# Values of the extra queries: one head per matmul, 64 weight columns on half of the array

**Profiler page.** The page is one execution under the profiler, slowest core; times in us unless marked ns, Lnnn a source line. Parts: engine busy times, 40 slices in busy tenths (PEclk is TensorE's granted clock), DMA queues, the critical chain, the costliest instruction groups (busy, mean ns, idle before and its releaser), DMA issues.

```text
span 403.2 us, 8451 instructions; the slowest of 8 cores (401.1 to 403.2 us)
## 1 busy us (share of the span) xinstructions
PE 397.4 (99%) x3248; PEld 382.4 (95%) x3248; DVE 161.8 (40%) x516; ACT 100.5 (25%) x237; POOL 69.8 (17%) x235
## 2 busy tenths in 40 slices
PE   7999999999999999999999999999999999999997
PEld 7998878889999999999999999899999999999997
DVE  3457887527543333332111245554433333320000
ACT  3123174432132221221000236513322222210000
POOL 1069930000022222222000000000222222220000
PEclk9999999999999999999999999999999999999999
DMA  6999999715989999889999986579998999988600
GB/s 182 315 337 327 238 343 307 272 61 172 321 284 292 280 291 285 290 252 272 271 290 308 310 291 229 170 176 300 319 285 289 294 288 265 282 268 256 232 15 14
DMA packets 31847, 103.56 MB, mean 257 GB/s; under 512 B 4000, under 2 KB 5792, under 8 KB 31680
## 3 DMA queue, kind: packets, MB, share of 16 engines
q1 hardware_dynamic: 29088, 100.09, 79.7%
q10 hardware_dynamic: 2720, 2.94, 2.3%
HBM read 100.37 MB, written 2.90 MB: 256 GB/s over the span
## 4 chain that ended last, share of the span: by engine, by line
PE 95%; DMA 2%; DVE 1%; ACT 0%; SPq 0%; issue 0%; ACTq 0%; DVEq 0%
PE ps L723 87%; DMA w<-in_w 2%; PE ps L800 1%; PE ps L916 1%; PE ps L757 1%; PE ps L855 1%; PE ps L935 1%; PE ps L811 0%; PE ps L901 0%; PE ps L882 0%; DVE z L1252 0%; PE ps L753 0%; DVE rt L1248 0%; PE ps L750 0%; PE ps L779 0%
## 5 line engine op out<-in xcount | busy, mean ns | idle before, releaser
L723 PE MATMUL ps<-h,w 128*128 128x134 f32 (+2 forms) x1824 | 220.6, 282 | 1.4 <-DMA w<-in_w 1.3
L723 PEld LDWEIGHTS ps<-h,w 128*128 128x128 f32 x1824 | 215.4, 190 | 5.1 <-DMA w<-in_w 1.8
L723 PE MATMUL ps<-g,w 128*128 128x134 f32 x704 | 81.0, 277 | 0.0
L723 PEld LDWEIGHTS ps<-g,w 128*128 128x128 f32 x704 | 80.8, 189 | 0.0
L1085 ACT ACTIVATE c_buf<-a_buf,cst 128x136 f32<-128x136 f32 x44 | 22.0, 500 | 84.5 <-DVE a_buf L1180 82.7
L654 POOL COPY state_out<-a_buf 128x4 f32<-128x4 f32 x44 | 8.2, 186 | 199.5 <-DVE a_buf L1180 199.5
L1167 DVE TENSOR_TENSOR x<-x,ps 128x134 f32<-128x134 f32 (+1 forms) x32 | 9.4, 294 | 81.6 <-PE ps L723 81.6
L1179 DVE TENSOR_TENSOR a_buf<-ps,factors 128x4 f32<-128x4 f32 x44 | 7.2, 163 | 78.1 <-PE ps L723 77.6
L723 PEld LDWEIGHTS ps<-z,w 128*128 128x128 f32 x256 | 29.9, 190 | 0.7 <-issue 0.7
L723 PE MATMUL ps<-z,w 128*128 128x136 f32 (+1 forms) x256 | 30.3, 279 | 0.0
L661 POOL TENSOR_TENSOR silu_t<-c_buf,factors 128x130 f32<-128x130 f32 x44 | 18.2, 414 | 67.7 <-ACT c_buf L1091 67.7
(11 more groups left out here) (141 smaller groups left out, 260.2 us busy)
## 6 DMA issues: line engine op xcount, KB each, us to landing
w<-in_w SPq DMA_DIRECT2D x169, 512.0 KB, 5.8
w<-in_w SPq DMA_DIRECT2D x16, 384.0 KB, 5.1
mem_x<-in_mem_t SPq DMA_DIRECT2D x1, 1024.0 KB, 18.6
x<-in_x_t SPq DMA_DIRECT2D x2, 272.0 KB, 4.6
out_y<-x ACTq DMA_DIRECT2D x4, 136.0 KB, 1.8
w<-in_w SPq DMA_DIRECT2D x2, 256.0 KB, 6.2
x_halo<-in_x_halo SPq DMA_DIRECT2D x2, 256.0 KB, 15.8
s_mk<-in_s_mk SPq DMA_DIRECT2D x1, 512.0 KB, 14.1
```

The source lines that it names most:

```text
L723: ins = pe.matmul(unit_out(b), w[:, n % RING, (k - k0) * P:(k - k0 + 1) * P], operand, start=(k0 + i == 0), stop=(k0 + i == end))
```

**Starting point.**

| what | value |
|---|---|
| time, median of 3 (lowest to highest) | 405.67 us (404.92 to 406.23) |
| the profiled execution's own time, and its span on the slowest core | 405.16 us, 403.2 us |
| TensorE matmuls busy | 397.4 us (99%), 3248 records |
| TensorE weight loads busy | 382.4 us (95%), 3248 records |
| VectorE busy | 161.8 us (40%) |
| L882, `mem_ext` values | 16 records, 2.0 us busy |
| L901, `win_ext` values | 16 records, 2.6 us busy (1.1, 0.8 and 0.7) |

**Task.**

```python
# layer 0: sliding-window attention, 12 query heads on 4 key/value heads of 64
p = e / (jnp.sum(e, axis=-1, keepdims=True) + jnp.exp(sink - m))
o = jnp.einsum('...hgqk,...khd->...qhgd', p.astype(v.dtype), v)
# both layers: 4-head cross attention into 256 memory tokens
p = jax.nn.softmax(s, axis=-1)
o = jnp.einsum('nhtm,nmhd->nthd', p.astype(mv.dtype), mv)
```

**Patch.** Each `values` matmul of the extra items becomes two, one for each head, with 64 weight columns instead of 128 and with only that head's probabilities as the moving operand: 4 columns instead of 8 in `mem_ext`, 12 instead of 24 in `win_ext`. The two write the lower and the upper 64 partitions of the same columns of the bank, in turn. The copies of VectorE read the same number of elements, from other columns.

```diff
--- before.py
+++ after.py
@@ -877,29 +877,31 @@
 
                     for t in range(2):
                         for kc in range(2):
-                            probs = pt[:, kc, 64 * t:64 * t + 64].rearrange("p (h n) -> p h n", h=2)[:, :, TS:2 * TS]
-                            out = ps[:, B_VALUE, at + 8 * t:at + 8 * (t + 1)].rearrange("p (h n) -> p h n", h=2)
-                            ins = pe.matmul(out, s_mv[:, l, kc, t * P:(t + 1) * P], probs, start=(kc == 0), stop=(kc == 1))
+                            for half in range(2):
+                                lanes = slice(64 * half, 64 * half + 64)
+                                f0, p0 = (2 * t + half) * HD, 64 * t + 32 * half + TS
+                                ins = pe.matmul(ps[lanes, B_VALUE, at + TS * t:at + TS * (t + 1)],
+                                                s_mv[:, l, kc, f0:f0 + HD], pt[:, kc, p0:p0 + TS],
+                                                start=(kc == 0), stop=(kc == 1))
                     ins.then_inc(valued, 1)
                     return
                 if kind == "win_ext":
 
 
-
-                    ext = [(t, s) for t in range(2) for s in range(2)]
+                    order = [(t, s, half) for t in range(2) for s in range(2) for half in range(2)]
                     j = 3
-                    for t, s in ext:
-                        fs = slice(t * P, (t + 1) * P)
-                        rows = slice(0, P)
+                    for t, s, half in order:
+                        lanes, f0 = slice(64 * half, 64 * half + 64), (2 * t + half) * HD
+                        fs = slice(f0, f0 + HD)
                         if part == 0:
-                            vals, p0 = (v_tok[:, 1, fs], s_v[:, fs])[s], s
+                            vals, rows, p0 = (v_tok[:, 1, fs], s_v[:, fs])[s], slice(0, P), s
                         else:
-                            vals, p0, rows = v_new[0:TS, s, fs], 2 + s, slice(0, TS)
-                        probs = pt[rows, p0, 64 * t:64 * t + 64].rearrange("p (h n) -> p h n", h=2)[:, :, 0:j * TS]
-                        out = ps[:, B_VALUE, at + 16 * j * t:at + 16 * j * (t + 1)]
-                        out = out.rearrange("p (h j s n) -> p s h j n", h=2, j=j, s=2)[:, s]
-                        ins = pe.matmul(out, vals, probs.rearrange("p h (j n) -> p h j n", j=j),
-                                        start=(part, t, s) == (0, 0, 0), stop=(part, t, s) == (1, 1, 1))
+                            vals, rows, p0 = v_new[0:TS, s, fs], slice(0, TS), 2 + s
+                        q0 = 64 * t + 32 * half
+                        probs = pt[rows, p0, q0:q0 + j * TS].rearrange("p (j n) -> p j n", j=j)
+                        out = ps[lanes, B_VALUE, at + 8 * j * t:at + 8 * j * (t + 1)]
+                        out = out.rearrange("p (j s n) -> p s j n", j=j, s=2)[:, s]
+                        ins = pe.matmul(out, vals, probs, start=(part, t, s) == (0, 0, 0), stop=(part, t, s) == (1, 1, 1))
                     if part:
                         ins.then_inc(valued, 1)
                     return
@@ -1359,14 +1361,14 @@
                 elif kind == "mem_ext":
                     for half in range(2):
                         lanes = slice(64 * half, 64 * half + 64)
-                        src = ps[lanes, B_VALUE, at:at + 16].rearrange("p (t h n) -> p h t n", t=2, h=2)[:, half]
+                        src = ps[lanes, B_VALUE, at:at + 2 * TS].rearrange("p (t n) -> p t n", t=2)
                         ins = dve.tensor_copy(z[lanes, XQ:XQ + 2, SAMPLE], src)
                 else:
                     j, t0 = 3, 0
                     for half in range(2):
                         lanes = slice(64 * half, 64 * half + 64)
                         for t in range(2):
-                            at_ = at + 16 * j * t + 8 * j * half
+                            at_ = at + 8 * j * t
                             src = ps[lanes, B_VALUE, at_:at_ + 8 * j].rearrange("p (j n) -> p j n", j=j)
                             ins = dve.tensor_copy(z[lanes, t0 + j * t:t0 + j * t + j, P:T], src)
                 ins.then_inc(output, 1)
```

**After the run.** Run time went down by 0.5%.

The changed kernel takes 403.72 us (median of 22 executions, 402.98 to 405.30), against 405.28 us for the kernel before (median of 22); the ratio is 0.995 with a 95% interval of 0.9937 to 0.9964. That is faster, by 1.5 to 2.6 us; the medians themselves lie 1.56 us apart. Some executions have a disturbed die and are much longer at a lower granted clock; the ratios and the times of the experiments leave them out, which are one of the kernel before (460.19 us; without it the median is 405.26), three of twelve with the two halves in turn, and three of four with the memory values eight times over, one half after the other.

The account below looks back on a forecast made before the run. The prediction took TensorE as the bound. The changed matmuls would go from 3.76 to about 4.0 us, 0.2 us more (-0.3 to +0.8), giving 405.8 us with a range of 404.7 to 407.2 us.

Parts of the forecast that it names:

- TensorE is the bound and that the change acts straight on the end: Whole chain: TensorE is 95% of the chain that ended last, so what the changed matmuls cost or save goes into the time.
- weight loads and not moving columns set the pace of the extra values: Extra items' value matmuls: with only 8 or 24 moving columns, weight loads set the pace, 121 ns at 128 columns, 54 at 64.
- 64 passes at 54 to 71 ns, 3.5 to 4.5 us: Changed value matmuls, both layers: 64 half-wide passes replace 32 and take about 4.0 us, against 3.76 us before.
- The 54 ns: Low price per half-wide pass: 8 loads of 64 columns in 0.43 us, and 16 passes on halves in 0.87 us.
- The upper end, 71 ns: High price per half-wide pass, from the scores of the extra queries: 10 passes alternating between halves in 0.71 us.
- The 0.97 us for layer 1 before: Layer 1's part of the 3.76 us that the value matmuls were taken to cost before the change.
- the sum for TensorE: Value matmuls of both layers: 3.76 us before, about 4.0 us after, so 0.2 us more, from -0.3 to +0.8 us.
- The extra changes between the full and the half array: Two stretches in layer 0 change between full and half array once more; the reason given for taking about 4.0 us.
- The feared way to slower: Short alternating matmuls can't hide their weight loads; 32 more passes at 121 ns cost 3.9 us, time 409.5 us.

**Why the prediction was wrong.**

The change made the kernel faster, 403.72 against 405.28 us, ratio 0.995 (0.9937 to 0.9964). The prediction was 405.8 us with a range of 404.7 to 407.2 us and gave a chance of 0.06 to a kernel that is faster by over 0.3%.

**The main cause.** Passes (a float32 matmul is two of them) on the two halves of the array's columns ran side by side when the halves alternated from matmul to matmul. Sixteen alternating passes with 64 weight columns took 0.57 us, 35 ns each, where eight passes with 128 weight columns had taken 0.80 to 1.00 us. With the same instructions ordered one half after the other sixteen took 0.82 us, 51 ns each, and the whole kernel took 404.75 us, ratio to the kernel before 0.9996 (0.9977 to 1.0016). So halving the weight columns by itself brought almost nothing; the alternation brought the gain. With the memory values repeated eight times the steady pace shows, at a granted clock of 1.00: 68 passes started within 2 us where the halves alternated, 35 where they did not. The Trainium skill states in TensorEngine Tiling (Array Packing), section Tiling Modes, that different tiles of the array can execute weight loads and matmuls in parallel. The trace agrees, with 29 against 57 ns a pass.

**That TensorE is the bound and that the change acts straight on the end: right.** TensorE is 95% of the chain in both kernels. The pieces of the chain that the change touches sum to -1.21 us, and the median core's span went from 402.2 to 401.1 us.

**That weight loads and not moving columns set the pace of the extra values: right.** With 128 weight columns and half the moving columns (4 instead of 8, 12 instead of 24) the pieces stayed at 0.79, 0.99 and 0.98 us, and the kernel took 405.20 us, ratio 0.9991 (0.9969 to 1.0013).

**The step that failed: 64 passes at 54 to 71 ns, 3.5 to 4.5 us.** They took 2.26 us. The 54 ns came from the values of the prompt queries, 16 passes on halves in 0.87 us, and were read as the price of a 64-column weight load. But these passes move 128 columns each, and other rows of the kernel before show what such columns cost. The first is the full array with 256 moving columns, the second the scores of the extra memory items, which have 64 weight columns and 256 moving columns:

```profile
72.39 3.46 PE ps L723 x16
```

```profile
69.58 0.92 PE ps L811 x8
```

A pass with 256 columns takes 216 ns on the full array and 115 ns on halves. With 128 columns on halves it takes 54 ns, in the same order of four passes on each half in turn. So the 54 ns go with the moving columns, and in these rows the halves were already working side by side. The price of a 64-column load is another: 57 ns on one half alone, which lies near 54 ns by chance, and 29 ns when both halves load. The sum therefore held no gain beyond 0.3 us.

The upper end, 71 ns, came from the scores of the extra queries in the sliding window, 0.71 us over ten passes of the chain. The trace has twelve passes there, 59 ns each. Four of these move only 4 columns, so a row that pointed to the price stood in the trace of the kernel before:

```profile
69.29 0.28 PE L823 MATMUL ps<-k_all,q_ext 128*64 128x4 f32 x4
```

Its passes start 28 ns apart, between 69.29 and 69.38 us; the 0.28 us run to the end of the last one, which lasts 0.20 us.

Two smaller errors stand beside this. The 0.97 us for layer 1 before were the busy time of its weight loads, while its piece of the chain is 0.79 us. And the forecast started from 405.67 us, a median of three executions; the median of 22 is 405.28 us. Of the 2.1 us between forecast and result, 1.4 us lie in the sum for TensorE (+0.2 forecast, -1.21 in the chain), 0.4 us in the starting time, and 0.3 us are not traced to a step.

**The extra changes between the full and the half array: right in kind.** The prediction set a part of its 4.0 us aside for two more such changes in layer 0. They show in the rows: the eight transposes behind the first place take 1.02 instead of 0.92 us, the projection behind the second and third 1.93 instead of 1.83 us; in layer 1, where two half-wide stretches now follow each other, the second takes 0.52 instead of 0.61 us. That is 0.11 us in all. The Trainium skill says in the same section of TensorEngine Tiling (Array Packing) that a change of the tiling mode drains TensorE, which fits these 0.10 us. No run separates this from other causes.

**The feared way to slower did not come.** Passes that keep 121 ns each would have made 64 of them cost 7.7 us; the trace shows 35 ns a pass.

**What stays open.** The chain and the median core give 1.1 to 1.2 us of the gain, the ratio 1.5 to 2.6 us. Most of the difference is the slowest core, 1.43 us above the median core in the executions before and 0.82 us after. The kernel with half the moving columns, whose TensorE pieces are those of the kernel before, shows 0.85 us as well, so that this part need not come from the change. The profiled executions point to the start: in the kernel before the first changed place begins at 80.09 us on the core with the shortest span (401.1 us) and at 82.24 us on the one with the longest (403.2 us), so their difference is there before the change acts. No run was made to settle it. Nor was an order between the two tried, such as two matmuls on each half in turn.

**What to carry to other kernels.**

When a matmul moves few columns, its price can be its weight load, and a split into two loads on the two halves of the columns can pay if the halves alternate from one matmul to the next: here 16 half-wide passes in 0.57 us against 8 full ones in 0.80 to 1.00 us. The order is part of the change: with one half after the other the same matmuls took 0.82 us, and no gain was left that could be told from the noise. Before a pace is read from a neighbouring row, ask what sets it there. Here 54 ns a pass went with 128 moving columns, and the four passes that moved 4 columns, 28 ns apart, were the ones to read.

**What the runs showed that was not expected.**

Long runs of these short passes cost TensorE its clock. With the memory values repeated eight times, 128 such passes in a row with the halves alternating, the granted clock on the slowest core, 1.00 until then (2.4 GHz), fell to 0.50 (1.2 GHz) by 88 us while TensorE was shown busy throughout, and the projection that followed took 3.71 us instead of 1.93. The timeline of this kernel in stretches of 2 us, with the granted clock behind the engines:

```profile
90.00:92.00 2.00, 2.00 (x5) 1.61 (x6) 0.75 (x6) 1.81 (x2) 0.00 (x0) 0.50 0.00 0
92.00:94.00 2.00, 2.00 (x10) 1.20 (x10) 0.42 (x1) 0.00 (x0) 0.00 (x0) 0.50 0.00 0
94.00:96.00 2.00, 2.00 (x21) 1.82 (x18) 0.50 (x3) 0.00 (x0) 0.00 (x0) 0.84 0.69 233
96.00:98.00 2.00, 2.00 (x14) 1.52 (x13) 0.00 (x0) 0.69 (x1) 0.00 (x0) 1.00 0.11 37
```

The clock was back at 1.00 by 96 us, after the projection and the next values had run. In the changed kernel the profiled execution shows a clock of 1.00 on all cores, with 16 or 32 such passes in a row.
